# Longer tails, spare room for the last weight units, and layer norms split over two engines in a two-block transformer kernel

### What does this kernel compute?

```python
D_MODEL, D_FF_2, ALPHA, LN_EPS = 1024, 2816, 4 ** 0.25, 1e-5
def layer_norm(x, g, b):
    mu = jnp.mean(x, axis=-1, keepdims=True)
    var = jnp.mean(jnp.square(x - mu), axis=-1, keepdims=True)
    return (x - mu) * lax.rsqrt(var + LN_EPS) * g + b

def swiglu(x, w_gate, w_up, w_down):
    return (jax.nn.silu(x @ w_gate) * (x @ w_up)) @ w_down

for i in range(2):
    x = layer_norm(ALPHA * x + 0.5 * swiglu(x, *ffn1[i]), ln_g[i, 0], ln_b[i, 0])    # f1, f3
    # mixer on x @ w_in: "rw" for i = 0, "sb" for i = 1; memory attention beside it
    x = layer_norm(ALPHA * x + heads @ w_out[i], ln_g[i, 1], ln_b[i, 1])             # wo0, wo1
    x = layer_norm(ALPHA * x + 0.5 * swiglu(x, *ffn2[i]), ln_g[i, 2], ln_b[i, 2])    # f2, f4
```

### What was edited?

The last five down units of f2, f3 and f4 and the last three of f1 no longer take a slot of the ring but one of a spare area at the top of SBUF; the units behind them take the ring slots in their order. The tail is five units for f2, f3 and f4 and stays three elsewhere. After f2 and f3 TensorE turns row block 0 ahead of the last unit of block 1, and the next product leads with four units instead of three. In all six norms the accumulator of the residual sum gives the row totals, ScalarE squares the centred rows with an accumulator, and VectorE writes the centred and scaled rows to PSUM; the bn_stats and bn_aggr instructions go. The split of one more weight unit inside the norm goes for f1, f2, f3 and f4 on VectorE and for f1, f2 and f3 on ScalarE.

```diff
 
 NR, NH = 4, 6
-TAIL = 3
+
+TAIL = {"f2": 5, "f3": 5, "f4": 5}
+SPARE = {"f1": 3, "f2": 5, "f3": 5, "f4": 5}
+tail_of = lambda layer: TAIL.get(layer, 3)
 UW = 1024
+TOP = 229312
 
...
 
+        spare = {}
+        for f, k in SPARE.items():
+            eh, el, _ = lay(TOP - 8 * UW * k, (f"{f}eh", [P, k, UW], F32R), (f"{f}el", [P, k, UW], F32R))
+            spare[f] = eh, el
...
         for i, (key, *_) in enumerate(plan):
             UNITS.setdefault(key, []).append(i)
-        after = lambda name, n0, j=-1: UNITS[name, n0][j] + NH + 1
+
+        spare_at = {UNITS[f + "d", 0][n - k]: (f, n) for f, k in SPARE.items() for n in range(k)}
+        slot_of, former, holds, n_ring = [], [], {}, 0
+        for i in range(NU):
+            slot_of.append(spare_at.get(i, n_ring % NH))
+            n_ring += i not in spare_at
+            former.append(holds.get(slot_of[i]))
+            holds[slot_of[i]] = i
+
+        def after(name, n0, j=-1):
+
+            return next((i for i in range(NU) if former[i] is not None and former[i] > UNITS[name, n0][j]), NU)
+
+        def slot(tiles, i):
+            if i in spare_at:
+                f, n = spare_at[i]
+                return spare[f][tiles][:, n, :]
+            return (wh, wl)[tiles][:, slot_of[i], :]
 
         def unit(i):
             _, _, nk, n = plan[i]
-            return nk, n, *(t[:, i % NH, :].rearrange("p (k n) -> p k n", k=nk) for t in (wh, wl))
+            return nk, n, *(slot(t, i).rearrange("p (k n) -> p k n", k=nk) for t in range(2))
 
...
-                        act.wait_ge(*pe_done.by("used", i - NH))
-                    act.activation(wh[:, i % NH, :], raw[:, i % NR, :], ACT.Copy).then_inc(act_done.new(("hi", i)), 1)
+                    if former[i] is not None:
+                        act.wait_ge(*pe_done.by("used", former[i]))
+                    act.activation(slot(0, i), raw[:, i % NR, :], ACT.Copy).then_inc(act_done.new(("hi", i)), 1)
...
+            def deviation(name, rb):
+
+                less = lambda k: st[:, 34 + 12 * rb + k:35 + 12 * rb + k]
+                act.wait_ge(*dve_done.by("less", name, rb))
+                if rb:
+                    act.wait_ge(*act_done.by("dev", name, 0))
+                fn(junk[:, :], x[:, rb, :], ACT.Square, "dev", name, rb, scale=1.0 / 32, bias=less(0), accum_out=less(2))
 
...
             ffn(1, -4)
+            deviation("f1", 0)
             turn("rw", 0)
-            more()
...
             hi_to(after("wo0", 0, 4))
+            deviation("wo0", 0)
             turn("g2", 0)
             more()
+            deviation("wo0", 1)
             turn("g2", 1)
-            ffn(2, -4)
+            ffn(2, -6)
+            deviation("f2", 0)
             turn("g3", 0)
-            more()
+            deviation("f2", 1)
             turn("g3", 1)
 
 
-            ffn(3, -4)
+            ffn(3, -6)
+            deviation("f3", 0)
             turn("sb", 0)
-            more()
+            deviation("f3", 1)
             turn("sb", 1)
 
...
             ffn(4, -1)
+            deviation("f4", 0)
...
 
             def ln_add(name):
 
+
                 n, scale_, to = NORMS[name]
+                total = lambda rb: st[:, 32 + 12 * rb:34 + 12 * rb]
+                less = lambda rb, k: st[:, 34 + 12 * rb + k:35 + 12 * rb + k]
+
+
+                centred = lambda rb, nh: ps[(2 if rb and to == "sb" else DN[rb][0]) + nh][:, :]
 
                 def sum_in(rb, nh):
-                    stt(x[:, rb, hs[nh]], ps[DN[rb][nh]][:, :], scale_ / ALPHA, x[:, rb, hs[nh]], ALU.mult, ALU.add, "sum", name, rb, nh)
+                    dve.scalar_tensor_tensor(out=x[:, rb, hs[nh]], in0=ps[DN[rb][nh]][:, :], scalar=scale_ / ALPHA,
+                                             in1=x[:, rb, hs[nh]], op0=ALU.mult, op1=ALU.add,
+                                             accum_out=total(rb)[:, nh:nh + 1]).then_inc(dve_done.new(("sum", name, rb, nh)), 1)
+
+                def mean(rb):
+                    dve.wait_ge(*dve_done.by("sum", name, rb, 1))
+                    ts(less(rb, 0), total(rb)[:, 0:1], total(rb)[:, 1:2], -1.0 / (32 * D), ALU.add, ALU.mult, "less", name, rb)
+                    ts(less(rb, 1), total(rb)[:, 0:1], total(rb)[:, 1:2], -1.0 / D, ALU.add, ALU.mult, "mean", name, rb)
+
+                def centre(rb):
+                    dve.wait_ge(*dve_done.by("mean", name, rb))
+                    dve.wait_ge(*gain_by(n))
+                    for nh, s in enumerate(hs):
+                        stt(centred(rb, nh), x[:, rb, s], less(rb, 1), gain_at(n)[:, s], ALU.add, ALU.mult, "centred", name, rb, nh)
+
+                def var(rb):
+                    m = 17 + 2 * rb
+                    dve.wait_ge(*act_done.by("dev", name, rb))
+                    ts(st[:, m:m + 1], less(rb, 2), 1.0, LN_EPS / ALPHA ** 2, ALU.mult, ALU.add, "ms", name, rb)
 
                 def norm(rb):
-                    c, m = 32 + 12 * rb, 16 + 2 * rb
-                    for nh in range(2):
-                        dve.wait_ge(*dve_done.by("sum", name, rb, nh))
-                        dve.bn_stats(st[:, c + 6 * nh:c + 6 * nh + 6], x[:, rb, hs[nh]]).then_inc(dve_done.new(("bn", name, rb, nh)), 1)
-                    dve.wait_ge(*dve_done.by("bn", name, rb, 1))
-                    dve.bn_aggr(st[:, m:m + 2], st[:, c:c + 12]).then_inc(dve_done.new(("mv", name, rb)), 1)
-                    dve.wait_ge(*dve_done.by("mv", name, rb))
-                    ts(st[:, m + 1:m + 2], st[:, m + 1:m + 2], 1.0, LN_EPS / ALPHA ** 2, ALU.mult, ALU.add, "ms", name, rb)
-                    dve.wait_ge(*gain_by(n))
-                    for s in hs:
-                        stt(x[:, rb, s], x[:, rb, s], st[:, m:m + 1], gain_at(n)[:, s], ALU.subtract, ALU.mult,
-                            "centred", name, rb, s.start)
                     dve.wait_ge(*pool_done.by("rs", name, rb))
                     dve.wait_ge(*gain_by(n + 1))
                     for nh, s in enumerate(hs):
-                        dve.wait_ge(*dve_done.by("centred", name, rb, s.start))
-                        stt(x[:, rb, s], x[:, rb, s], st[:, 20 + rb:21 + rb], gain_at(n + 1)[:, s], ALU.mult, ALU.add,
+                        dve.wait_ge(*dve_done.by("centred", name, rb, nh))
+                        stt(x[:, rb, s], centred(rb, nh), st[:, 20 + rb:21 + rb], gain_at(n + 1)[:, s], ALU.mult, ALU.add,
                             "norm", name, rb, nh)
 
                 dve.wait_ge(*pe_done.by("dn", name, 0))
                 sum_in(0, 0)
                 sum_in(0, 1)
+                mean(0)
+                centre(0)
+                var(0)
                 norm(0)
+                if name in TAIL and to:
+                    turn(to, 0)
                 dve.wait_ge(*pe_done.by("dn", name, 1))
                 sum_in(1, 0)
-                if to:
+                if name not in TAIL:
                     turn_half(to, 0, 0)
                 sum_in(1, 1)
-                if to:
+                mean(1)
+                if name not in TAIL:
                     turn_half(to, 0, 1)
+                centre(1)
+                var(1)
                 norm(1)
-                more()
+                if name not in SPARE:
+                    more()
                 if to:
...
                 if came:
                     last.then_inc(pe_done.new(*came), 1)
 
-            def x_lead(name, n0, banks, turned):
-                for j in range(3):
+            def x_lead(name, n0, banks, turned, lead=3):
+                for j in range(lead):
                     x_half(name, n0, j, 0, xh, xl, banks, turned)
 
-            def x_rest(name, n0, banks, turned):
-                x_half(name, n0, 3, 0, xh, xl, banks, turned)
+            def x_rest(name, n0, banks, turned, lead=3):
+                for j in range(lead, 4):
...
                         part(n, 1).then_inc(pe_done.new(("used", i)), 1)
-                for n in range(len(units) - TAIL, len(units)):
+                for n in range(len(units) - tail, len(units)):
+                    if n == len(units) - 1 and layer in TAIL and NORMS[layer][2]:
+                        turn_normed(NORMS[layer][2], layer, 0)
                     last = part(n, 1)
                     if n < len(units) - 1:
...
                 hb, hh, hl = ffn_tiles[f]
-                x_lead(f"f{f}g", 0, (2, 3), turned)
+                lead = 4 if layer in SPARE else 3
+                x_lead(f"f{f}g", 0, (2, 3), turned, lead)
                 rest(turned, layer, 1)
-                x_rest(f"f{f}g", 0, (2, 3), turned)
+                x_rest(f"f{f}g", 0, (2, 3), turned, lead)
...
                     pe.wait_ge(*dve_done.by("ryl", n // 2 - 1))
             turn_normed("g2", "wo0", 0)
             ffn(2, "g2", turn_normed, "wo0")
-            turn_normed("g3", "f2", 0)
 
 
             ffn(3, "g3", turn_normed, "f2")
-            turn_normed("sb", "f3", 0)
             pe.wait_ge(*dve_done.by("sum", "f3", 1, 0))
-            x_lead("sb", 1536, (0, 1), "sb")
```

(35 more changed lines are left out.)

### What does the profiler show before the change?

How to read it: one execution, slowest core, us unless ns; L and a number is a source line. 1 busy time by engine, 2 the same in 40 slices (tenths; PEclk the granted TensorE clock), 3 DMA queues, 4 the chain that set the end, 5 groups by cost and what they waited for, 6 DMA issues and landing times.

```text
span 1567.5 us, 22981 instructions
## 1 busy us (share of the span) xinstructions
PE 1468.9 (94%) x9697; PEld 1324.5 (84%) x9697; DVE 907.8 (58%) x1177; ACT 723.5 (46%) x1015; POOL 96.8 (6%) x122
## 2 busy tenths in 40 slices
PE   7899899999999999994998999999999998899997
PEld 5787877998789987893787899879998797789986
DVE  4765646555465556578546655565554665565554
ACT  4654544444354442874312544435444366454441
POOL 3001000000000000000211000000000112300000
PEclk9999999999999999986999999999999999999999
DMA  8634626665575654631002656547656562265651
GB/s 284 223 113 148 242 75 192 181 191 193 164 220 171 202 193 129 195 121 54 15 14 81 215 175 201 189 135 242 188 176 204 153 208 81 68 215 175 201 189 67
DMA packets 121606, 254.04 MB, mean 162 GB/s; under 512 B 8040, under 2 KB 33824, under 8 KB 121248
## 3 DMA queue, kind: packets, MB, share of 16 engines
q1 hardware_dynamic: 117200, 237.07, 48.4%
q0 software_dynamic: 4304, 15.51, 3.2%
HBM read 251.50 MB, written 1.05 MB: 161 GB/s over the span
## 4 chain that ended last, share of the span: by engine, by line
PE 79%; DVE 11%; ACT 5%; DMA 2%; issue 2%; POOL 0%; ACTq 0%; DVEq 0%; POOLq 0%
PE ps L1676 77%; DVE wl L1035 2%; DVE xres L1049 2%; DMA raw<-in_w_in 1%; ACT wh L511 1%; DVE st L1105 1%; DVE junk L1043 1%; ACT bsa L521 1%; DVE gb L1043 1%; PE ps L1768 1%; DVE st L1052 1%; DVE xl L1043 1%; PE ps L1789 0%; DMA raw<-in_w_xq 0%; DMA gb<-in_g_mix_pre 0%
## 5 line engine op out<-in xcount | busy, mean ns | idle before, releaser
L1035 DVE TENSOR_TENSOR wl<-raw,wh 128x1024 fp32r<-128x1024 f32 x448 | 545.6, 1226 | 472.5 <-ACT wh L511 470.4
L511 ACT ACTIVATE wh<-raw 128x1024 fp32r<-128x1024 f32 x448 | 469.7, 1058 | 481.6 <-PE ps L1676 437.2
L1676 PE MATMUL ps<-xh,wh 128*128 128x256 f32 x1792 | 505.3, 282 | 3.0 <-DVE xl L1043 3.0
L1676 PE MATMUL ps<-xl,wh 128*128 128x256 f32 x1792 | 502.4, 280 | 0.0
L1676 PE MATMUL ps<-xh,wl 128*128 128x256 f32 x1792 | 502.3, 280 | 0.0
L1676 PEld LDWEIGHTS ps<-xh,wh 128*128 128x128 f32 x1792 | 339.2, 189 | 6.1 <-DVE xl L1043 3.6
L1676 PEld LDWEIGHTS ps<-xl,wh 128*128 128x128 f32 x1792 | 339.1, 189 | 0.3
L1676 PEld LDWEIGHTS ps<-xh,wl 128*128 128x128 f32 x1792 | 339.0, 189 | 0.0
L1676 PE MATMUL ps<-wh,fhh 128*128 128x512 f32 x440 | 171.2, 389 | 0.0
L1676 PE MATMUL ps<-wl,fhh 128*128 128x512 f32 x440 | 171.2, 389 | 0.0
L1676 PE MATMUL ps<-wh,fhl 128*128 128x512 f32 x440 | 171.2, 389 | 0.0
(11 more groups left out here) (338 smaller groups left out, 1466.5 us busy)
## 6 DMA issues: line engine op xcount, KB each, us to landing
raw<-in_ffn_w_gate SPq DMA_DIRECT2D x88, 512.0 KB, 3.8
raw<-in_ffn_w_up SPq DMA_DIRECT2D x88, 512.0 KB, 3.9
raw<-in_ffn_w_down SPq DMA_DIRECT2D x88, 512.0 KB, 4.0
raw<-in_w_out SPq DMA_DIRECT2D x24, 512.0 KB, 3.5
raw<-in_w_gate SPq DMA_DIRECT2D x22, 512.0 KB, 3.9
raw<-in_w_up SPq DMA_DIRECT2D x22, 512.0 KB, 3.8
raw<-in_w_down SPq DMA_DIRECT2D x22, 512.0 KB, 4.2
raw<-in_rwkv_w_in SPq DMA_DIRECT2D x22, 512.0 KB, 4.3
```

Of the source, the lines that this page charges most:

```text
L511: act.activation(wh[:, i % NH, :], raw[:, i % NR, :], ACT.Copy).then_inc(act_done.new(("hi", i)), 1)
L1035: dve.tensor_tensor(wl[:, i % NH, :], raw[:, i % NR, :], wh[:, i % NH, :].bitcast(F32), ALU.subtract).then_inc(dve_done.new(("lo", i)), 1)
L1676: return pe.matmul(o, l, r, start=start, stop=stop, skip_group_check=True)
```

### How fast was the old version?

| what | value |
|---|---|
| time, median of 3 runs | 1572.31 us (1561.75 to 1572.93) |
| profiled execution, its own time | 1568.85 us |
| its span in the profile | 1567.5 us |
| TensorE (PE) busy | 1468.9 us, 94% |
| VectorE (DVE) busy | 907.8 us, 58% |
| ScalarE (ACT) busy | 723.5 us, 46% |
| GpSimd (POOL) busy | 96.8 us, 6% |
| mean DMA rate | 162 GB/s |
| chain that ended last | PE 79%, DVE 11%, ACT 5%, DMA 2%, issue 2% |

### Faster or slower?

About level: a run takes 0.34% less time than it did.

Over 20 runs of each, the changed kernel takes 1563.79 us and the kernel before 1568.32 us in the median; the ratio is 0.9966 with a 95% interval of 0.9957 to 0.9974. The medians lie 4.5 us (0.29%) apart; the ratio is an estimate of its own from fast runs alone (one run of the kernel before took 2449.27 us), and says 0.34% or 5.3 us. The median of 1572.31 us that stands ahead of the prediction came from three runs only, and is 4.0 us above the one of 20. The profiled span went from 1567.5 to 1563.2 us.

What follows compares the result with a forecast made beforehand. TensorE was taken to bound the kernel (94% of the span), so only its idle times could shrink. 3.5 + 1 + 1.3 - 0 = 5.8 us off 1572.31 gave about 1566.5 us, between 1557 and 1574 us.

Steps and rivals of the forecast that it cites:

- The two joints behind f2 and f3: Between feed-forward layers: longer tail hides block 0's norm and early splits free 1.15 us; 1.5 to 2 us less each, 3.5 in all.
- block 1's norm would outlast the lead of four units: At the joints behind f2 and f3: the second row block's norm still runs about 1 us longer than the lead.
- The joint behind f1: After the first feed-forward layer: only the weight split leaves the path, 1 us less.
- The end: Behind the last matmul: the longer tail gets two of four pieces in 2.61 us done earlier, 1.3 us less.
- The new norm gives 0 behind the two output projections: After wo0 and wo1, where only the norm changes: counted as 0, at worst 0.3 us more each.
- the square and two hand-overs: In the norm: a ScalarE Square of about 1.06 us plus two hand-overs replace 1.21 us of VectorE statistics, hardly shorter.
- The strongest way to slower: In twelve norms: accumulating sums much longer than 0.65 us and costlier hand-overs add 1.4 us each on the path, giving 1589 us.

### Why the prediction came out near the time, and where its steps missed

The change made the kernel 0.34% faster (ratio 0.9966, interval 0.9957 to 0.9974; medians of 1563.79 us against 1568.32 us). **The main cause is the longer tail of the down projections together with spare room for their last units.** A stage here runs from the transposes by which TensorE turns back the first chunk of one feed-forward layer to those of the next. The stage from f2 to f3 became 2.51 us shorter, 187.09 us for 189.60 us, and TensorE's waits in it fell from 2.52 to 0.97 us. With the old norm put back and all else changed, the kernel had the whole gain (ratio 0.9960, and 2.49 us off that stage). With the tail at three units and the turn of block 0 behind it, the ratio was 0.9991 and the stage 0.38 us shorter; without the spare room, with a lead of three units and the splits in the joint, the ratio was 0.9994 and the stage 1.04 us longer.

The new norm is not without worth: put alone into the kernel before, it gave a ratio of 0.9979 and took 0.69 us off that stage. But it and the schedule do not add up, since both shorten the same waits. Two limits of this evidence: within the schedule, turning block 0 ahead of the last unit was not separated from the tail, nor the lead of four units from the room; and not all that these kernels lost is waiting. Behind f3, 1.5 of the 2.58 us that the short tail lost against the changed kernel are TensorE at a lower clock, and from f2 to f3 the kernel without room lost 3.55 us, of which 1.79 us are waits and the rest busy time, in part at a lower clock.

The time forecast, 1566.5 us, was 5.8 us below a median of three runs (1572.31 us) that 20 runs put at 1568.32 us. The measured 1563.79 us lies 2.7 us below the forecast, though the gain by the medians was smaller than forecast, 4.5 us.

Step by step, the prediction said:

- *The two joints behind f2 and f3 give 1.5 to 2 us each, 3.5 us in all.* The stage from f2 gave 2.51 us, and the joint behind f3 1.53 us, 4.0 us in all. The sum was 0.5 us short, and the reason given for its limit did not hold: it said that block 1's norm would outlast the lead of four units by about 1 us. In the trace the norm is over first. Its last piece on VectorE, with the power on GpSimd before it, ends at 1053.1 us, and TensorE ends the lead at 1053.38 us. The 1.0 us that TensorE still waits is the eviction of the first four of block 1's transposes (0.61 us on ScalarE, 0.70 us on VectorE). That is why the old norm does equally well here (187.11 and 187.09 us).
- *The joint behind f1 loses only the split of a weight unit, which gives 1 us.* From the transposes of f1 to the first long run of matmuls behind the joint, the time went from 163.25 to 162.92 us, and to 162.33 us in a second trace of the same kernel: 0.3 to 0.9 us, and none of it need be the split. This step failed: the split was not on the path there. In the kernel before it ran on VectorE from 625.99 us for 1.22 us, while TensorE's transposes of block 1 took 1.98 us at a granted clock of 0.50, and VectorE then stood idle for 0.16 us until the eviction that TensorE waited for. In the changed kernel, without the split, the same transposes take 1.98 us again; in the second trace they take 1.37 us at a mean clock of 0.70. With the norm alone changed and this split left in, the joint was 0.50 us shorter.
- *The end gives 1.3 us.* It gave 1.46 us, and 1.06 us of them hang on the tail: with the tail at three units 0.40 us were left.
- *The new norm gives 0 behind the two output projections, at worst 0.3 us more each.* This step missed, to the good side. From the first residual sum to the next transposes of the feed-forward layer the joint behind wo0 went from 43.29 to 42.61 us, and behind wo1, with the new norm alone, from 43.29 to 42.60 us: 0.7 us less each. The prediction set the square and two hand-overs against the statistics that go, and said nothing of the power on GpSimd; that is the term it had wrong. Behind wo0 the power took 1.00 us before and 0.58 us in the new norm. The lines below show block 0. Statistics and aggregate (1.42 us) go and small operations (0.25 us) come; but the centring, which ran beside the power before, now stands ahead of it. From first sum to the norm's last step it is 4.15 us before and 3.88 us now, and 4.06 and 3.64 us for block 1. With a power of 1.00 us (an estimate from these lines) the two would have come out 0.2 us longer and equal, near the forecast of 0. In the changed kernel the joint behind wo1 shows only 0.20 us, since TensorE ran part of the lead there at a lower clock (43.09 us with a granted clock of 0.96).
- *Nothing was said of the stages between the joints.* This is the largest miss. In the stick-breaking block behind f3 the changed kernel lost 2.9 us, 2.77 us of them in two stretches, 23.66 to 24.71 us and 16.82 to 18.54 us, at granted clocks of 0.93 for 1.00 and 0.82 for 0.90. A group of eight matmuls took 2.77 us instead of 1.47 us. The same two lengths, 24.71 and 18.54 us, came in a second trace of the kernel. The norm alone lost 1.7 us over the same matmuls, and the schedule alone 0.9 us.
- *The strongest way to slower was that accumulating sums run much longer than 0.65 us.* They did not: 685 ns for 683 ns, with 0.08 us for each read of the accumulator.

The end of the joint behind f1 in the kernel before (chain: start us, us, what), with no weight split in it:

```profile
625.47 1.98 PE ps L1768 x8
...
627.47 0.61 ACT xh L518
...
628.10 0.70 DVE xl L1043
```

Block 0's norm behind wo0 in the kernel before, from the statistics to the norm's last step:

```profile
855.88 1.20 DVE st L1105 x2
...
857.11 0.22 DVE st L1107
...
857.50 0.75 DVE xres L1049 x2
858.25 0.49 issue
858.74 0.76 DVE xres L1049
```

and in the changed kernel, from the centring on:

```profile
855.51 1.22 DVE ps L1092 x2
...
857.08 0.58 POOL st L388
...
857.68 0.76 DVE xres L1092
```

So the total came out well because misses offset each other. Against the 5.8 us forecast, the first pair of traces has 0.7 us more gained at the joints behind f2 and f3 and at the end (0.5 and 0.2), 0.9 us more behind wo0 and wo1, and 0.5 us more outside the joints (0.39 us ahead of f1, 0.08 us between its joint and wo0), but 0.7 us less behind f1 and 2.9 us lost in the stick-breaking block: 4.3 us less are left, as the spans have it. That this lies near the 4.5 us of the timed runs is in part luck too, since the part ahead of f1, which the change leaves alone, took 465.21 and 457.85 us in two traces of the changed kernel.

The trace agrees in so far as the lowest clock, 0.82, is in a stretch with waits between short groups, where TensorE is busy for 13.45 of 18.54 us. That does not tell the two kernels apart: the kernel before was busy for less of the same stretch, 11.39 of 16.82 us, and had 0.90. Why the new timing makes more of it slow was not isolated: no run filled those waits with other matmuls, and so this much is read from the traces and not shown by an experiment.

On top of the new schedule no gain of the new norm is visible: 1562.91 us with the old norm, 1562.90 us with the new one. The stage from f3 to f4, which holds one of the two joints where it gains, even took 321.13 us with the new norm and 319.47 us with the old one; the stick-breaking block took 1.86 us more there, at the lower clock, which outweighs what the norm gave behind wo1.

### What carries over to other kernels?

When a matmul engine waits for a norm between layers, reorder matmuls it already has into that gap first, and make sure that those matmuls do not hold the buffers that the next layer's weights need. Here the new schedule took 0.40% off the time with the old norm and 0.34% with the new one, while, both with the new norm, the longer tail without the room, or the room without the longer tail, left a gain of a tenth of a per cent or less, below the 0.21% of the norm alone. Count who ends last in the joint before shortening any operation in it: behind f1 a split that ended early was counted as 1 us, and once TensorE has the longest queue, as behind f2, a shorter norm is worth nothing. And expect that a shift of a few microseconds moves which sparse matmuls run at the lower clock. All four variants and the changed kernel lost 0.9 to 2.8 us of one block to it, up to as much as the gain that is sought, so judge a stage by its granted clock and its waits beside its length.

### What did the runs show of the hardware that was not expected?

GpSimd's power on a 128x1 column took little more than half as long in the new norm. In the kernel before, f2 to f3:

```profile
L362 POOL TENSOR_TENSOR st<-st,mhalf x2: 981/989/997, 1047.2 to 1054.1; 128x1 f32<-128x1 f32 x2
```

and in the changed kernel (shortest, median and longest, in ns):

```profile
L388 POOL TENSOR_TENSOR st<-st,mhalf x2: 544/553/562, 1043.3 to 1051.1; 128x1 f32<-128x1 f32 x2
```

With the schedule changed and the old norm kept it stayed at 988 ns. In the old norm VectorE runs its centring, with two operands in SBUF, during the power; in the new one the centring is over when the power starts, at 1050.88 us plus 0.15 us for VectorE's last operation and 1051.11 us for the power. The Trainium skill, "SBUF — State Buffer", section "SBUF: two separate sides", says that VectorE and GpSimd share one pair of ports under an exclusive lock, which a VectorE operation with two SBUF inputs takes against a GpSimd operation that reads SBUF. The 989 and 553 ns agree with it, though no run here changed the overlap alone. The shorter power is what the new norm's gain hangs on: VectorE now sits idle for 0.66 to 0.68 us in each block to wait for it, where it was centring before, and with the old 0.98 us the wait would be 0.43 us longer (an estimate from the two durations), about as much as the norm of a block gained behind wo0, 0.27 and 0.42 us.

An accumulator on VectorE's sum came as an extra instruction of 0.08 us while the sum itself kept its length (685 ns for 128x512 on average, 683 ns before), so totals of rows are nearly free in a sum that is made anyway.
